# The engine of each key eviction chosen from a table, and the order of units and of transfers changed, in a transformer layer on eight cores

### Which function is being tuned?

```python
def _layer(x, mod, p, ctx_ckv=None, ctx_kr=None, rope=None):
    shift_a, scale_a, gate_a, shift_f, scale_f, gate_f = mod
    h = _rms(x, p['g_attn_pre']) * (1.0 + scale_a) + shift_a
    proj = h @ p['w_in']                      # 1024 -> 256 | 128 | 32 | 512 | 512
    ...
    q = (_rms(cq, p['g_q']) @ p['w_uq']).reshape(B, T, MLA_HEADS, QK_NOPE + QK_ROPE)
    ckv = _rms(ckv, p['g_kv'])
    # k_nope, val = ckv @ w_ukv (8 heads, 64 + 64); latent tokens also see 256 cached ones
    ...
    attn = _attend(q, k, val)                 # softmax(q k^T * 96**-0.5) v
    sgu = _sgu(u, v, p['w_sgu'], p['b_sgu'], p['g_sgu'], p['beta_sgu'])
    mix = jnp.concatenate([attn, sgu], axis=-1) @ p['w_o']
    x = x + gate_a * _rms(mix, p['g_attn_post'])
    h = _rms(x, p['g_ffn_pre']) * (1.0 + scale_f) + shift_f
    f = jnp.square(jax.nn.relu(h @ p['w_ff1'])) @ p['w_ff2']
    x = x + gate_f * _rms(f, p['g_ffn_post'])
    return x, ckv, kr
```

### What was edited?

Each half of a key unit now has a name of its own ("Ke" the even head, "Ko" the odd one) that is looked up in ON_ACT; an engine that owns both halves evicts them one after the other and signals once, one that owns none takes no part. Of forty halves, six even ones go to ScalarE and seven odd ones to VectorE. Nine of the twenty units are emptied by one engine (four by ScalarE, five by VectorE), and in two the engines are swapped. The rest of ON_ACT changes too, as do WORK from its fifth unit on and LOADS: `c` goes ahead of `uqr`, `u` and `v` ahead of the modulation blocks 4 to 6, and two of the late residual and feed-forward transfers move. No arithmetic changes.

```diff
 WORK = [
-    "cT.S.1 cT.S.0 lT.S ctx qr.0 sq.O.0 K.S.0.512 qs.0 V.S.0 K.S.1.512 sq.O.1 rq.0 q.S.3 V.S.1 sq.O.2 sq.O.3 kr.S qr.1 qs.1 V.S.2 K.S.0.0 q.S.4 xr.O q.S.0",
+    "cT.S.1 cT.S.0 lT.S ctx qs.0 qr.0 rq.0 sq.O.0 V.S.0 K.S.1.512 q.S.4 K.S.0.0 q.S.2 V.S.1 q.S.3 kr.S V.S.2 K.S.0.512 sq.O.1 sq.O.2 qr.1 q.S.1 sq.O.3",
...
-    "h.P0.6 m.7.1 h.P0.7 s.S.7.4 pv.S.7.2 K.S.0.768 lat.P0.0 K.S.1.768 lat.P0.1 lat.P0.2 lat.P0.3 pv.S.7.3 s.S.0.3 pv.S.7.4 ms.P0 m.8.0 s.S.0.4 lr.P0",
+    "h.P0.6 h.P0.7 pv.S.7.2 m.7.1 K.S.0.768 s.S.7.4 lat.P0.0 lat.P0.1 lat.P0.2 lat.P0.3 sgu.S.2 s.S.0.3 pv.S.7.3 ms.P0 den.S.7 s.S.0.4 sgu.S.3 lr.P0",
...
-    "K.P1.2.0 s.P1.0.0 sgu.P1.0 s.P1.1.0 o.P0.0.1 o.P0.1.0 or.P0.0 pv.P1.0.0 q.P1.3 s.P1.2.0 fin.P0.0 o.P0.1.1 s.P1.3.0 pv.P1.1.0 den.P1.0 s.P1.4.0",
+    "o.P0.0.0 o.P0.0.1 q.P1.6 s.P1.0.0 s.P1.1.0 q.P1.3 sgu.P1.0 o.P0.1.0 s.P1.2.0 pv.P1.0.0 den.P1.0 sgu.P1.1 fin.P0.0 o.P0.1.1 pv.P1.1.0 or.P0.0 den.P1.1",
...
-    "or.P0.3 den.P1.7 fin.P0.2 f1.0 f1.1 fin.P0.3 aT.P1.3 f1.2 f1.3",
+    "h2.7 aT.P1.0 fin.P0.2 fin.P0.3 f1.0 f1.1 f1.2 aT.P1.3 f1.3",
 ]
 
 ON_ACT = """
-V.P0.0 V.P0.2 V.P0.3 V.P1.1 V.P1.3 V.S.0 V.S.1 V.S.3 V.S.5 V.S.9 aT.P0.0 aT.P0.1 aT.P0.2 aT.P0.3 aT.P1.1 aT.P1.3 aT.S.1 aT.S.2 cT.P0.1 cT.P1.0 cT.P1.1
-cT.S.0 h.O.0 h.O.5 h.O.6 h.P0.3 h.P0.6 lat.O.0 lat.O.1 lat.O.2 lat.O.3 lat.P0.1 lat.P0.3 lat.P1.0 lat.P1.2 q.P0.2 q.P0.3 q.P1.1 q.P1.2 q.P1.3 q.P1.4
-q.P1.5 q.S.0 q.S.2 q.S.4 q.S.6
+Ke.P0.2.0 Ke.P0.3.0 Ke.P1.0.0 Ke.P1.3.0 Ke.S.1.512 Ke.S.1.768 Ko.P0.0.0 Ko.P0.2.0 Ko.P0.3.0 Ko.P1.1.0 Ko.P1.2.0 Ko.S.0.0 Ko.S.1.0 Ko.S.1.512
+Ko.S.1.768 Ko.S.2.0 Ko.S.2.512 Ko.S.2.768 Ko.S.3.512 V.P0.2 V.P0.3 V.P1.0 V.P1.3 V.S.0 V.S.1 V.S.4 V.S.9 aT.P0.0 aT.P0.1 aT.P0.3 aT.P1.0 aT.P1.1
+aT.S.0 aT.S.1 aT.S.3 cT.P0.1 cT.P1.0 cT.P1.1 cT.S.1 h.O.0 h.O.6 h.P0.0 lat.O.0 lat.O.3 lat.P0.2 lat.P1.0 lat.P1.1 lat.P1.2 lat.P1.3 q.P0.4 q.P0.7
+q.P1.1 q.P1.2 q.P1.5 q.P1.7 q.S.0 q.S.2 q.S.4 q.S.5
 """.split()
 
 LOADS = [
-    "m.2 bs m.1 m.3 lat.0 lat.1 uqr c ctx x.O m.6 v ones m.4 u m.5 m.7 x.P0 m.10 m.8 m.9 m.11 o x.P1 r.S r.P0.0 w2.0 w1.1 w1.0 r.P0.1 w2.1 w1.3 w1.2 w2.3",
-    "w1.4 w2.2 w1.5 w2.4 w2.5 w1.6 w1.7 w2.6 w2.7",
+    "m.2 bs m.1 m.3 lat.0 lat.1 c uqr ctx x.O u v m.5 ones m.6 m.4 m.7 x.P0 m.10 m.8 m.11 m.9 o x.P1 r.S w1.0 r.P0.0 w1.1 w2.0 w2.1 r.P0.1 w1.3 w1.2 w2.3",
+    "w2.2 w1.5 w2.4 w1.4 w2.5 w1.6 w1.7 w2.6 w2.7",
 ]
 
 
...
     def on_act(name):
         return name in ON_ACT
 
+    def key_on_act(g, h, c0):
+
+        return on_act("%s.%s.%d.%d" % ("Ko" if h % 2 else "Ke", g, h // 2, c0))
+
     def turned_out(name):
 
         return bank(name).out_act if on_act(name) else bank(name).out_dve
...
                 pe.wait_ge(*turned_out("q.%s.%d" % (g, h)).at(("q", g, h)))
                 for c0 in (0, 512) if g == "S" else (0,):
                     kb = bank("K.%s.%d.%d" % (g, h // 2, c0))
-                    pe.wait_ge(*(kb.out_act if h % 2 else kb.out_dve).at(("K", g, h // 2, c0)))
+                    pe.wait_ge(*(kb.out_act if key_on_act(g, h, c0) else kb.out_dve).at(("K", g, h // 2, c0)))
             if i == 3:
                 pe.wait_ge(*kr_dve.at(("O", "all")))
                 kb = bank("K.S.%d.768" % (h // 2))
-                pe.wait_ge(*(kb.out_act if h % 2 else kb.out_dve).at(("K", "S", h // 2, 768)))
+                pe.wait_ge(*(kb.out_act if key_on_act("S", h, 768) else kb.out_dve).at(("K", "S", h // 2, 768)))
             if g == "S":
                 for j in range(2):
                     kt = 2 * i + j
...
 
         def keys(g, p, c0):
             m, b = width(c0), bank("K.%s.%d.%d" % (g, p, c0))
+            own = [i for i in range(2) if key_on_act(g, 2 * p + i, c0)]
+            if not own:
+                return
             act.wait_ge(*b.full.at(("K", g, p, c0)))
             if g == "P0":
                 act.wait_ge(*S[S_LAST % 2].full.at(("s", S_LAST)) if p == 3 else S[P0_V_LAST % 2].full.at(("s", P0_V_LAST)))
-            act.activation(out=kT(g, 2 * p + 1, c0, m)[0:64, :], in_=b.ap[64:128, 0:m], func=AF.Copy).then_inc(b.out_act.mark(("K", g, p, c0)))
+            for i in own:
+                last = act.activation(out=kT(g, 2 * p + i, c0, m)[0:64, :], in_=b.ap[64 * i:64 * i + 64, 0:m], func=AF.Copy)
+            last.then_inc(b.out_act.mark(("K", g, p, c0)))
 
         def values(g, k):
             if on_act("V.%s.%d" % (g, k)):
...
 
         def keys(g, p, c0):
             m, b = width(c0), bank("K.%s.%d.%d" % (g, p, c0))
+            own = [i for i in range(2) if not key_on_act(g, 2 * p + i, c0)]
+            if not own:
+                return
             dve.wait_ge(*b.full.at(("K", g, p, c0)))
             if g == "P0":
                 dve.wait_ge(*S[S_LAST % 2].full.at(("s", S_LAST)) if p == 3 else S[P0_V_LAST % 2].full.at(("s", P0_V_LAST)))
-            dve.tensor_copy(kT(g, 2 * p, c0, m)[0:64, :], b.ap[0:64, 0:m]).then_inc(b.out_dve.mark(("K", g, p, c0)))
+            for i in own:
+                last = dve.tensor_copy(kT(g, 2 * p + i, c0, m)[0:64, :], b.ap[64 * i:64 * i + 64, 0:m])
+            last.then_inc(b.out_dve.mark(("K", g, p, c0)))
 
         def values(g, k):
             if not on_act("V.%s.%d" % (g, k)):
```

### Where does the old version spend its time?

One profiled execution on the slowest core, in us unless ns is written; L12 is line 12 of the kernel. 1 busy time (PEld: TensorE's weight loads), 2 busy tenths in 40 slices (PEclk: granted clock), 3 DMA queues, 4 the chain that ended last, 5 costly groups with the idle time before them and its releaser, 6 DMA issues.

```text
span 616.7 us, 13367 instructions; the slowest of 8 cores (611.3 to 616.7 us)
## 1 busy us (share of the span) xinstructions
PE 570.6 (93%) x4306; PEld 352.1 (57%) x4306; DVE 314.5 (51%) x725; ACT 289.3 (47%) x626; POOL 38.7 (6%) x83
## 2 busy tenths in 40 slices
PE   3698799978999999899999999999999999999996
PEld 1443355645445545555766666666666666667762
DVE  4716847648598886745224332533353253316341
ACT  3336989837676578535413321432342233214231
POOL 8110010000110010100100000000000000000000
PEclk9998999789999999899999999999999999999999
DMA  7999994994885289899990400130011002001001
GB/s 174 170 172 235 168 173 150 126 141 101 139 289 97 48 188 201 149 163 171 172 171 22 99 3 0 69 36 1 1 70 36 1 34 71 0 1 70 1 2 68
DMA packets 28335, 61.46 MB, mean 100 GB/s; under 512 B 16865, under 2 KB 18157, under 8 KB 24174
## 3 DMA queue, kind: packets, MB, share of 16 engines
q0 software_dynamic: 9072, 48.32, 41.5%
q1 hardware_dynamic: 19198, 12.29, 8.5%
HBM read 86.23 MB, written 6.96 MB: 151 GB/s over the span
## 4 chain that ended last, share of the span: by engine, by line
PE 75%; DMA 9%; issue 5%; ACT 4%; DVE 4%; POOL 2%; SPq 1%; DVEq 0%; ACTq 0%; POOLq 0%
PE ps L831 26%; PE ps L852 22%; DMA w_lat_bf<-w_lat 5%; PE ps L805 5%; PE ps L865 4%; DMA xfP<-xp 3%; PE ps L611 3%; PE ps L703 2%; PE ps L711 2%; PE ps L753 2%; PE ps L647 1%; PE ps L776 1%; SPq L1806 1%; PE ps L757 1%; PE ps L552 1%
## 5 line engine op out<-in xcount | busy, mean ns | idle before, releaser
L831 PE MATMUL ps<-h2T,w 128*128 128x256 bf16 x1536 | 195.4, 273 | 2.1 <-ACT rl L1084 1.4
L831 PEld LDWEIGHTS ps<-h2T,w 128*128 128x128 bf16 x1536 | 149.1, 98 | 56.0 <-issue 3.6
L1084 ACT ACTIVATE rl<-ps 128x256 f32<-128x256 f32 x192 | 73.5, 384 | 190.9 <-PE ps L831 179.4
L852 PE MATMUL ps<-w,hid 128*128 128x512 bf16 x640 | 160.2, 379 | 1.3 <-DVE hid L1578 1.3
L1578 DVE TENSOR_TENSOR hid<-rl 128x256 bf16<-128x256 f32 x166 | 69.9, 424 | 136.8 <-ACT rl L1084 129.1
L852 PEld LDWEIGHTS ps<-w,hid 128*128 128x128 bf16 x640 | 62.2, 98 | 49.5 <-issue 1.5
L1023 ACT ACTIVATE PT<-ps 128x1024 bf16<-128x1024 f32 x56 | 55.8, 1020 | 7.0 <-PE ps L753 5.9
L805 PE MATMUL ps<-w_o_bf,catT 128*128 128x512 bf16 x192 | 44.7, 379 | 1.8 <-issue 1.3
L1104 ACT ACTIVATE junk<-ps 128x512 bf16<-128x512 f32 x24 | 14.4, 602 | 37.3 <-PE ps L852 23.9
L805 PEld LDWEIGHTS ps<-w_o_bf,catT 128*128 128x128 bf16 x192 | 18.3, 98 | 21.1 <-issue 2.8
L865 PE MATMUL ps<-w,kept 128*128 128x512 bf16 x104 | 26.2, 379 | 0.0
(11 more groups left out here) (290 smaller groups left out, 680.8 us busy)
## 6 DMA issues: line engine op xcount, KB each, us to landing
w<-w_ff POOLq DMA_DIRECT2D x16, 1024.0 KB, 16.6
wmB<-w_mod POOLq DMA_DIRECT2D x8, 1024.0 KB, 17.6
wmA<-w_mod POOLq DMA_DIRECT2D x4, 1024.0 KB, 21.0
xfP<-xp POOLq DMA_DIRECT2D x8, 512.0 KB, 18.3
xfS<-xs POOLq DMA_DIRECT2D x4, 512.0 KB, 8.7
xfO<-xs POOLq DMA_DIRECT2D x4, 512.0 KB, 41.1
w_o_bf<-w_o POOLq DMA_DIRECT2D x1, 2048.0 KB, 17.6
x<-xs POOLq DMA_DIRECT2D x4, 512.0 KB, 6.9
```

The lines of the kernel that those rows point to most:

```text
L831: mm = pe.matmul(b.ap[:, 0:256], w1[fc // 4][:, kc, (fc % 4) * 128:(fc % 4 + 1) * 128], h2T[sg % 2][:, kc, :], start=kc == 0, stop=kc == 7)
L852: mm = pe.matmul(b.ap, hid[r][:, i * 128:(i + 1) * 128], w2[fc // 4][:, fc % 4, half * 512:(half + 1) * 512], start=fc == 0, stop=fc == 31)
L1084: act.activation(out=rl[fc % 2][:, :], in_=b.ap[:, 0:256], func=AF.Relu).then_inc(b.out_act.mark(("f1", sg, fc)))
```

### How fast was the old version?

| what | value |
|---|---|
| time, median of 3 runs | 619.37 us (618.71 to 620.87) |
| the profiled execution's own time | 617.78 us, span 616.7 us |
| cores | 611.3 to 616.7 us, mean granted clock 0.981 to 0.990 |
| TensorE busy | 570.6 us (93%) |
| VectorE, ScalarE busy | 314.5 us (51%), 289.3 us (47%) |
| the chain that ended last, by share | PE 75%, DMA 9%, issue 5%, ACT 4%, DVE 4% |
| TensorE busy in 60:90, 90:120, ... 240:270 us | 24.8, 28.5, 24.4, 28.8, 29.0, 29.2, 26.9 of 30 us |
| TensorE's waits for VectorE's key halves, 60 to 150 us | 0.5 us ahead of L691, 0.3 us ahead of L753 |

### Did it help?

Change in run time: +0.95%.

The changed kernel takes 625.64 us (median of 4; 624.97 to 625.70), the kernel before 619.42 us on the same chip (median of 4): 6.2 us more, ratio 1.0095 with a 95% interval of 1.0075 to 1.0114. The profiled execution itself took 625.67 us. Disturbed executions are left out of all times, ratios and averages of this document.

The account below looks back on a forecast made before the run. The prediction took TensorE to bound the kernel and summed 619.4 - 3 (reordering) + 1 (lower clock) to about 617.4 us, with a range of 612.5 to 623.0 us.

Parts of the forecast that it names:

- a gain of 2 us net: Between 60 and 270 us: about 3 us gained by reordering, less 1 us returned to a lower granted clock.
- The order of transfers was looked at only for the latent weights: First 42.3 us: they end on the latent weights, whose place in the transfer list is unchanged, so that stretch stays.
- Reordering recovers a sixth of TensorE's 18.4 us of idle time: From 60 to 270 us: the new order was given a sixth of TensorE's missing 18.4 us, about 3 us.
- One us goes back where denser matmuls meet a lower clock: 1 us returned to a lower granted clock, which was 0.94 at 120 to 150 and 240 to 270 us.
- The moved key halves matter little: Key halves, thirteen of forty changing engine: banks free about 0.6 us later, mostly hidden; direct gain under 1 us.
- The strongest way to slower: Nine one-engine pairs fall where that engine is full, each adding 0.6 us; near 624 us; slower by over 0.3% had 0.25.
- The unnamed 3.1 us stall near 128 us: TensorE stall ahead of a key projection at 127.7 us, no releaser named; may be code or transfer, may reappear elsewhere.

### Why was the prediction wrong?

It said 617.4 us (612.5 to 623.0), with faster as the likeliest outcome; the kernel takes 625.6 us instead of 619.4 us. Two steps failed: the forecast left the order of the later transfers out, which cost about 3.5 us and took the time out of the range, and it gave the new order of units a gain of 2 us net where that order, with its engines, lost 2.7 us.

**The main cause is one swap in the list of transfers.** The change issues block 11 of the modulation weights ahead of block 9 (1 MB each), and TensorE needs block 9 near 143 us and block 11 near 175 us. On seven of eight cores TensorE waits for block 9, by 0.5 to 3.7 us, and on the six that wait for over 1 us a granted clock of 0.50 follows, on two of them for over 8 us. With the two blocks swapped back and nothing else the changed kernel takes 621.23 us, 2.7 us more than the kernel before instead of 6.2 us: about 3.5 of the 6.2 us are gone (3.3 us by the ratios, 1.0095 and 1.0042). With the whole old list of transfers it takes 620.88 us, 2.1 us more than the kernel before, so the other moves in that list cost nothing that could be measured.

**Point by point.**

- *The order of transfers was looked at only for the latent weights, which end the first 42 us.* This step failed, and it is the largest part of the loss: the sum had no term for the later transfers, and they cost about 3.5 us. The later part of the list was never matched with the units that need the blocks. Both lists were in the diff.
- *Reordering recovers a sixth of TensorE's 18.4 us of idle time, about 3 us.* Wrong in sign. On the mean core idle time between 60 and 300 us rose from 17.9 to 20.4 us, and is 19.7 us with the swap undone. The share was a guess that no row carried. The new order did gain early: with the swap undone the last score of the first group of tokens comes at 147.5 us on the mean core instead of 151.8 us. It gave that back later, 2.0 us of it before the first score of the next group of tokens, and in the end the mean core is 0.5 us and the slowest 2.7 us above the kernel before.
- *One us goes back where denser matmuls meet a lower clock.* The size was too small and the reason wrong. The time lost to the clock between 60 and 300 us (slice length times one minus the granted clock) rose from 7.0 to 9.4 us on the mean core, and is 7.0 us again with the swap undone. What rose and fell with the swap is low clock right behind a wait of TensorE, not in denser work: that is 2.1 of the 2.4 us. The Trainium skill describes this (TensorE: Matmul & The Clock Gate, section "HAM oscillation — how this bites in real kernels"): waits for operands bring the array to half rate and the next work starts cold. The traces agree: on one core the clock was 0.50 from 146 to 154 us behind a wait of 3.2 us, and 1.00 there with the swap undone and no wait.
- *The moved key halves matter little: a bank comes free 0.6 us later, mostly hidden, and the direct gain is under 1 us.* No gain showed, and little cost. A half took 675 ns on VectorE and 594 ns on ScalarE, as before (677 and 594), and the kernel before with only the key halves moved takes 619.06 us against 618.8 us, ratio 1.0022 (1.0000 to 1.0044).
- *The strongest way to slower is nine key pairs, emptied by one engine, on the path, 9 x 0.6 us, for 624 us.* The measured 625.6 us came near it by another way, which is chance: with only the key halves moved, in the old order, the interval ends 2.7 us above the kernel before, half of these 5.4 us. (The sum itself is 619.4 + 5.4 = 624.8 us.)
- *The unnamed 3.1 us stall near 128 us may reappear elsewhere.* With the new order it is gone: seven of eight cores of the kernel before stand there for 1.2 to 3.4 us, and none of the changed kernel for over 0.4 us. In the changed kernel's chain the wait for block 9, some 15 us later, came in its stead; with the swap undone no core has that wait either. What the stall waits for stays open.

What remains, 2.7 us (ratio 1.0042, 1.0015 to 1.0070), belongs to the new order of units with its engines. Its mean core is near the old one, its slowest core is not: with the swap undone the traces show TensorE waiting for VectorE, which stands in its queue behind the DMA transposes of the last group's input. The four cores that wait there for 2.1 to 3.1 us take 614.4 to 617.3 us, the other four 608.1 to 611.4 us. That this wait makes the spread was not tried, so the cause of this part stays open. Order and engines hang together: with the old list of transfers the new order with the old engines takes 626.35 us, the new engines with the old order 621.75 us, and both together 620.88 us.

### What carries over to other kernels?

When a diff reorders transfers, write for each one the time at which its first reader wants it and the time at which the kernel issues it, and compare the gap with the landing times in the trace: here a gap of 19.2 us was enough for the first block of a pair (16.2 us) and not for the second (21.7 us). Price a wait of TensorE with the clock behind it: here 1.9 us of waiting on the mean core went with 3.6 us of its time. Test an order and an assignment that were fitted together as a pair, since each alone says little, and read all cores: the slowest one sets the time, and here it moved by 2.7 us while the mean core moved by 0.5 us.

### What did the runs show of the hardware?

- A 3.2 us wait of TensorE on core 1 of the changed kernel was followed by a granted clock of 0.50 from 146 to 154 us; cores 3 and 5, with a wait of 0.5 us and none at this block, kept 1.00 from 142 to 158 us.
- Two transfers of 1 MB issued 0.5 us apart landed one after the other, 6 us apart (139.9 and 146.0 us on core 1). The Trainium skill (DMA: Bandwidth & Descriptors, section "Two DMAs through the same engine are not ordered") says that the descriptors within one queue of one DMA engine start in order. The traces agree, in both orders of the pair: with block 9 issued second TensorE waited for it until 146.1 us on core 1, and with block 9 issued first it was there at 144.2 us, before the later of the two landings (145.0 us).
- The DMA transposes of the last group's input took 3.1 to 4.7 us to land in the kernel before, up to 5.9 us in the changed one and up to 7.0 us with the swap undone, though their size is the same.
